# A decoder trunk: the second expert chunk goes into the values' space, W_o runs by column halves, and three orders in the front change

## The diff under test

The first 4,096 columns of `vq` (place A) now take the second expert chunk, as soon as the last product with the values is done and ahead of the second half of W_o; the high parts of the heads move from that space to the end of `qkT`. W_o's products go by column halves: both tiles of half 0, then both of half 1; the residual, its transposes, the router's products and the three-part split of the residual follow that order (`turn`). The three orders in the front: at the start of layer 0 the splits of the first chunk are put between the splits of h, and two matmuls on constants follow the transposes; and in both layers the split of the second half of chunk 7 moves ahead of step 2's work on VectorE.

```diff
@@ chunk_places
-    order, swaps = ["C", 1, 4, "A", 2, 3, 0, 5, "B", "D"], [(), (6,), (5,), (4,), (3,), (2,), (1,), (3, 5), (), ()]
+    order, swaps = ["C", "A", 1, 4, 2, 3, 0, 5, "B", "D"], [(), (1, 6), (2, 5), (4,), (3,), (2,), (1,), (3, 5), (), ()]
...
+def turn(t, h):
+
+    return 2 * h + t
...
-LO_STEP.update({9: (9, 0, 2), 10: (9, 2, 2), 1: (7, 0, 2), 2: (7, 2, 2), 17: (11, 0, 2), 18: (11, 2, 2)})
+LO_STEP.update({9: (9, 0, 2), 10: (9, 2, 2), 1: (7, 0, 2), 17: (11, 0, 2), 18: (11, 2, 2)})
...
-        head_hi = qkf_split[:, 0:8 * T].rearrange("p (c t) -> p c t", c=8)
+        head_hi = qkT_split[:, CHUNK:CHUNK + 8 * T].rearrange("p (c t) -> p c t", c=8)
@@ front_used
-            return wo_psum, l * 4 + (n - W_O + 3)
+            return wo_psum, l * 4 + 2 * (n - W_O + 1)
@@ place_used
                 if m == "A":
-                    return front_used(l, FOX_OUT)
+                    return pv_psum, l * UNITS + UNITS
@@ SyncE, front
-                    if n == W_O:
-                        sp.wait_ge(*place_used(l, 0, 0))
-                        pair_chunk(l, 0, 0)
+                    if n >= W_O:
+                        sp.wait_ge(*place_used(l, 0, n - W_O))
+                        pair_chunk(l, 0, n - W_O)
@@ SyncE, experts
-                        if (p, i) > (0, 0):
+                        if (p, i) > (0, 1):
@@ ScalarE, h of layer 0
                 for b in range(4):
+                    if l == 0 and b >= 2:
+                        split_hi(0, b - 2, 1)
                     act.wait_ge(hT_psum, l * 8 + b + 1)
...
-                for q in range(2 if l else 0, QUARTERS):
+                for q in range(2, QUARTERS):
                     split_hi(0, q, 1)
@@ VectorE, h of layer 0
                     if l:
                         split_lo(0, b, 1)
+                    elif b >= 2:
+                        split_lo(0, b - 2, 1)
...
-                    for q in range(QUARTERS):
+                    for q in range(2, QUARTERS):
                         split_lo(0, q, 1)
@@ VectorE, attention steps
                 for s in range(MAPS + 3):
+                    if s == 2:
+                        split_lo(7, 2, 2)
                     if s < MAPS:
@@ VectorE, after W_o
                 residual(0, 0)
+                residual(1, 0)
+                transposed(0, 0)
+                transposed(1, 0)
                 residual(0, 1)
-                transposed(0, 0)
                 done()
                 square_mean(NORM2, 0)
-                residual(1, 0)
-                transposed(1, 0)
                 residual(1, 1)
@@ TensorE, transposes (after the loop over c)
+                    if l == 0:
+                        for _ in range(2):
+                            group(ps[:, 4, 0:3 * P], [(ident[:, :], mask[:, :])])
@@ TensorE, W_o
                 for g in range(4):
-                    t, h = g // 2, g % 2
+                    t, h = g % 2, g // 2
...
                         if c == KD // 2:
-                            residual_transposes(1, 0)
-                            router_logits(0, 1)
+                            residual_transposes(1, 0) if g == 2 else residual_transposes(0, 1)
+                            if g == 3:
+                                router_logits(1, 0)
...
-                    group3(ps[:, 4 + g, :], list(zip(m, chunk(W_O + h, slice(0, 512)))),
-                           before if t == 0 else midway if g == 3 else None).then_inc(wo_psum, 1)
+                    def both_of(c):
+                        before(c)
+                        midway(c)
+                    group3(ps[:, 4 + 2 * t + h, :], list(zip(m, chunk(W_O + h, slice(0, 512)))),
+                           [before, None, both_of, midway][g]).then_inc(wo_psum, 1)
                     if g == 1:
                         residual_transposes(0, 0)
                     if g == 2:
-                        residual_transposes(0, 1)
                         pe.wait_ge(late_in, 16 * LATE)
                         router_logits(0, 0)
-                router_logits(1, 0)
+                router_logits(0, 1)
                 residual_transposes(1, 1)
                 router_logits(1, 1)
```

More of the change, by code:

```diff
@@ L548, in rest @@
                 def rest(t, h):
-                    pool.wait_ge(x_hi_ready, l * 4 + 2 * t + h + 1)
+                    pool.wait_ge(x_hi_ready, l * 4 + turn(t, h) + 1)
                     pool.tensor_tensor(half_of(x_rest, t, h), half_of_rows(xr, t, h), half_of(x_parts[0], t, h),
@@ L554, in low @@
                 def low(t, h):
-                    pool.wait_ge(x_mid_ready, l * 4 + 2 * t + h + 1)
+                    pool.wait_ge(x_mid_ready, l * 4 + turn(t, h) + 1)
                     pool.tensor_tensor(half_of(x_parts[2], t, h), half_of(x_rest, t, h), half_of(x_parts[1], t, h),
@@ L562, in _ @@
                 rest(0, 0)
+                rest(1, 0)
+                low(0, 0)
                 rest(0, 1)
                 power(NORM2)
-                low(0, 0)
+                low(1, 0)
                 low(0, 1)
-                rest(1, 0)
-                low(1, 0)
                 power(NORM2 + 1)
@@ L711, in x_high @@
                 def x_high(t, h):
-                    act.wait_ge(x_ready, l * 4 + 2 * t + h + 1)
+                    act.wait_ge(x_ready, l * 4 + turn(t, h) + 1)
                     act.activation(half_of(x_parts[0], t, h), half_of_rows(xr, t, h), ACT.Copy).then_inc(x_hi_ready, 1)
                 def x_middle(t, h):
-                    act.wait_ge(x_rest_ready, l * 4 + 2 * t + h + 1)
+                    act.wait_ge(x_rest_ready, l * 4 + turn(t, h) + 1)
                     act.activation(half_of(x_parts[1], t, h), half_of(x_rest, t, h), ACT.Copy).then_inc(x_mid_ready, 1)
+                x_high(0, 0)
+                x_high(1, 0)
+                x_middle(0, 0)
                 for t in range(TT):
-                    x_high(t, 0)
-                    if t:
-                        x_middle(t, 0)
                     x_high(t, 1)
-                    act.wait_ge(hT_psum, l * 8 + 4 + 2 * t + 2)
+                    act.wait_ge(hT_psum, l * 8 + 4 + turn(t, 1) + 1)
                     for c in range(4, 8 - 2 * t):
@@ L729, in _ @@
                     if t == 0:
-                        x_middle(t, 0)
+                        x_middle(1, 0)
                     x_middle(t, 1)
@@ L1080, in residual @@
                 def residual(t, h):
-                    dve.wait_ge(wo_psum, l * 4 + 2 * t + h + 1)
+                    dve.wait_ge(wo_psum, l * 4 + turn(t, h) + 1)
                     xh = xr[:, t, 512 * h:512 * (h + 1)]
@@ L1089, in transposed @@
                     g2 = route_gain[:, at:at + n].unsqueeze(2).broadcast_to([P, n, P])
-                    dve.wait_ge(hT_psum, l * 8 + 4 + 2 * t + h + 1)
+                    dve.wait_ge(hT_psum, l * 8 + 4 + turn(t, h) + 1)
                     dve.tensor_tensor(hT[:, at:at + n, P * t:P * (t + 1)],
@@ L1550, in residual_transposes @@
                 def residual_transposes(t, h):
-                    pe.wait_ge(x_ready, l * 4 + 2 * t + h + 1)
+                    pe.wait_ge(x_ready, l * 4 + turn(t, h) + 1)
                     for c in range(4):
```

## What the kernel has to compute

```python
for l in range(DEPTH):                       # DEPTH = 2
    h = rms_norm(x, ln1_g[l]);  proj = h @ w_in[l]
    qa, ka, va, qf, kf, vf, fz, gz = split(proj)
    # branch A: differential attention (8 maps), branch B: forgetting attention (8 heads)
    ya = merge_heads(rms_norm(oa0 - lam * oa1, subln_g[l])) @ w_diff_out[l]
    yf = merge_heads(of) @ w_fox_out[l]
    g_a, g_f = sigmoid(gz)
    x = x + (g_a * ya + g_f * yf) @ w_o[l]
    h2 = rms_norm(x, ln2_g[l])
    # top-1 of 4 groups, then top-2 of 8 experts in it; 32 experts, FF = 512
    for g in range(4):
        hid = silu(h2 @ w_gate[g]) * (h2 @ w_up[g]) * gate[g]
        out = out + hid @ w_down[g]
    x = x + out
```

## Baseline

| what | value |
|---|---|
| median of 3 runs | 1340.77 us (1336.94 to 1341.7) |
| the profiled execution | 1335.3 us, span 1333.6 us, granted clock 0.989 |
| TensorE (PE) busy | 1272.1 us, 95% |
| VectorE (DVE), ScalarE (ACT), GpSimd (POOL) busy | 503.0, 314.7, 73.7 us |
| DMA | 465.64 MB, mean 349 GB/s |
| expert stage of layer 0 and of layer 1 | from 227 to about 669 us and from 887 to the end |
| chain of waits | PE 74%, DMA 17%, DVE 5% |

### Profiler output for the unedited kernel

One profiled execution on the slowest core, in us unless ns is written; L12 is line 12 of the kernel. 1 busy time (PEld: TensorE's weight loads), 2 busy tenths in 40 slices (PEclk: granted clock), 3 DMA queues, 4 the chain that ended last, 5 costly groups with the idle time before them and its releaser, 6 DMA issues.

```text
span 1333.6 us, 18124 instructions
## 1 busy us (share of the span) xinstructions
PE 1272.1 (95%) x7801; PEld 741.5 (56%) x7801; DVE 503.0 (38%) x1020; ACT 314.7 (24%) x510; POOL 73.7 (6%) x59
## 2 busy tenths in 40 slices
PE   7999998999999999999989999989999999999997
PEld 5788996444444344444368899854444444444342
DVE  6978774122112211112189687642211221112111
ACT  5545542101010100100164556310101010100011
POOL 1410003000000000000024000120000000000000
PEclk9999999999999999999999999999999999999999
DMA  8543559999999999999954335799999999999996
GB/s 258 210 161 126 191 195 401 429 427 427 428 426 428 427 428 428 427 428 425 412 181 178 140 115 190 269 430 428 425 430 425 428 427 428 427 428 427 428 422 262
DMA packets 67015, 465.64 MB, mean 349 GB/s; under 512 B 11090, under 2 KB 12148, under 8 KB 39284
## 3 DMA queue, kind: packets, MB, share of 16 engines
q1 hardware_dynamic: 66000, 464.15, 84.3%
q10 hardware_dynamic: 932, 0.28, 0.1%
HBM read 463.37 MB, written 1.05 MB: 348 GB/s over the span
## 4 chain that ended last, share of the span: by engine, by line
PE 74%; DMA 17%; DVE 5%; DVEq 2%; issue 1%; ACT 1%; POOL 1%; SPq 0%; ACTq 0%
PE ps L1626 38%; PE ps L1333 8%; PE ps L1346 6%; DMA ring<-in_w_exp_up_dram 6%; PE ps L1348 6%; PE ps L1347 6%; DMA vq<-in_w_exp_gate_dram 5%; DMA ring<-in_w_exp_gate_dram 5%; PE ps L1723 4%; PE ps L1696 2%; DMA ring<-in_w_in_dram 1%; DVE ring_split L832 1%; PE ps L1683 1%; POOL rstd L545 1%; DVEq L979 1%
## 5 line engine op out<-in xcount | busy, mean ns | idle before, releaser
L1626 PE MATMUL ps<-ring,qkd 128*64 128x512 f32 x1216 | 346.8, 600 | 10.2 <-DMA vq<-in_w_exp_gate_dram 4.4
L1626 PEld LDWEIGHTS ps<-ring,qkd 128*64 128x64 f32 x1216 | 110.0, 138 | 156.1 <-issue 155.8
L1346 PE MATMUL ps<-ring_split 128*128 128x256 f32 (+1 forms) x448 | 152.6, 341 | 11.8 <-DVE ring_split L832 9.8
L1626 PE MATMUL ps<-ring,qkT 128*64 128x512 f32 x512 | 155.8, 595 | 0.0
L1347 PE MATMUL ps<-ring_split 128*128 128x256 f32 (+1 forms) x448 | 147.9, 330 | 0.0
L1348 PE MATMUL ps<-ring_split 128*128 128x256 f32 (+1 forms) x448 | 147.8, 330 | 0.0
L832 DVE TENSOR_TENSOR ring_split<-ring,ring_split 128x2048 fp32r<-128x2048 f32 (+1 forms) x64 | 128.0, 2021 | 6.0 <-ACT ring_split L611 5.8
L1221 DVE SCALAR_TENSOR_TENSOR qkT_split<-ps,slot_gate,qkd_split 128x512 fp32r<-128x512 f32 x64 | 48.0, 751 | 206.2 <-ACT qkd_split L744 206.2
L1187 DVE TENSOR_TENSOR pick<-slot_no,place 128x128 bf16<-128x128 f32 x64 | 15.8, 288 | 255.3 <-PE ps L1333 255.1
L1203 DVE SCALAR_TENSOR_TENSOR qkT<-ps,slot_rstd,qkT 128x512 f32<-128x512 f32 x32 | 36.1, 1129 | 191.6 <-PE ps L1626 191.6
L611 ACT ACTIVATE ring_split<-ring 128x2048 fp32r<-128x2048 f32 (+1 forms) x64 | 106.5, 1697 | 5.3 <-DMA ring<-in_w_in_dram 5.3
(11 more groups left out here) (272 smaller groups left out, 1803.7 us busy)
## 6 DMA issues: line engine op xcount, KB each, us to landing
ring<-in_w_exp_down_dram SPq DMA_DIRECT2D x40, 2048.0 KB, 31.4
ring<-in_w_exp_gate_dram SPq DMA_DIRECT2D x38, 2048.0 KB, 26.1
ring<-in_w_exp_up_dram SPq DMA_DIRECT2D x38, 2048.0 KB, 32.4
ring<-in_w_in_dram SPq DMA_DIRECT2D x19, 2048.0 KB, 7.9
qkT<-in_w_exp_gate_dram SPq DMA_DIRECT2D x8, 2048.0 KB, 27.5
vq<-in_w_exp_up_dram SPq DMA_DIRECT2D x8, 2048.0 KB, 24.7
gT<-in_w_exp_up_dram SPq DMA_DIRECT2D x6, 2048.0 KB, 21.9
xr_hT<-in_w_exp_up_dram SPq DMA_DIRECT2D x6, 2048.0 KB, 26.4
```

Of the source, the lines that this page charges most:

```text
L1346: mm(out_ap, a_hi, b_hi, start=(i == 0), stop=False)
L1626: last = mm(ps[half, bank, :], a[:, half], b[e], start=(i == 0), stop=(i == len(parts) - 1))
```

## Expected

The prediction took the weight stream to bound each layer's expert stage. It summed 2 x (1.6 from the stream + 0.9 from the moved split) = 5.0 us, so 1340.8 - 5.0 = 1335.8 us, range 1330 to 1341.

## Timing with the edit

Run time stayed within half a per cent, down by 0.3%.

| | before | after |
|---|---|---|
| median of 19 runs | 1340.28 us (1336.94 to 1342.32) | 1336.36 us (1332.67 to 1339.35) |
| ratio, 95% interval | | 0.997 (0.9962 to 0.9978): 4.0 us less, 2.9 to 5.1 |
| the profiled execution | 1335.3 us, span 1333.6 | 1332.67 us, span 1330.9 |

What follows compares the result with a forecast made beforehand.

Steps and rivals of the forecast that it cites:

- The expert stage is bound by the stream: Expert stage of each layer: the weight stream moves 427 GB/s without a break from 460 to 560 us; PE waits for chunks.
- The second chunk's own transfer, 4.9 us: Expert stream: the second chunk moves into idle queue ahead, leaving 4.9 us less to carry later; claimed not to be the gain.
- the backlog at the end of W_o: Queue at the end of W_o: backlog until about 216.3 us goes, so the next chunk starts near 214.7, 1.6 us per layer.
- Each layer gains 1.6: Expert stage: the earlier stream start shortens each layer by 1.6 us; the rest becomes idle queue.
- the strongest way to the other side: Second round: place 1's up chunk is released 3.5 us later; if the queue is dry, layers lose 3.5, gain 2.5: 1342.8 us.
- The moved split gives 0.9 us per layer: Attention steps: the 2.28 us split, put ahead, fills DVE's 1.10 us idle time; gain about 0.9 us per layer.
- The reordered start of layer 0 brings nothing: Start of layer 0: reorder and extra matmuls gain nothing; DVE waits 4.68 us for ScalarE's split of the second projection chunk.

## Looking back

### Why the prediction held, and where it was wrong

The main cause of the 4.0 us (2.9 to 5.1), as far as the runs tell, is neither of the two parts that the title names first. It is one of the three orders in the front: VectorE's split of the second half of chunk 7, moved ahead of attention step 2. It acts twice: it fills idle time of VectorE, 0.74 us per layer in the traces, and it shortens a wait of TensorE from 2.0 to 1.3 us. After the wait of 2.0 us the granted clock fell to 0.5, the 1.2 GHz level, in 3 of 8 layers seen, at 1.5 us each; after that of 1.3 us in none of 6. The moved split alone took 5.2 us (3.4 to 7.1) off the kernel before; with the split put back, the changed kernel was only 1.5 us (0 to 3.1) faster than the one before. Filling that wait with products of constants, which shortens nothing else, took 2.1 (0.9 to 3.4). W_o by column halves starts the expert stream about 1.4 us earlier per layer, of which the expert stages of the two traces kept 0.5 and 1.0. The three parts, 1.5 + 2.1 + 1.5, make 5.1, at the upper edge of what was timed. The runs don't share it out more finely: column halves alone took 3.4 us (1.5 to 5.2), and that and the moved split's 5.2 don't add up to the change.

- **The expert stage is bound by the stream.** Held: 427 GB/s from 460 to 560 us before and after, with TensorE at 92 and 93 us of 100.
- **The second chunk's own transfer, 4.9 us, isn't the gain.** Held, and shown: with the values' space alone the kernel took 1342.3 us beside 1340.6 (ratio 0.9996 to 1.0017). The queue stood empty from about 200 to 206 us instead, until the next place came free.
- **What counts is the backlog at the end of W_o: 1.6 us per layer.** The start was right: the lead was 1.5 us in layer 0. With column halves alone the kernel took 3.4 us less (1.5 to 5.2), and its stream's own lead of 1.3 us at 237.5 was 1.5 at 640.
- **Each layer gains 1.6.** This step failed in layer 0: the expert stages became 0.5 and 1.0 us shorter. What the prediction named as the strongest way to the other side, that place 1 is refilled half an up phase later in the second round and the queue may be dry by then, at 3.5 us per layer, came true in part: place 1's refill went out at 237.69 instead of 234.08, the queue fell to 315 GB/s from 237.5 to 240, and 0.9 us of lead was lost, about a quarter of what was feared. Place A's refill stood behind place 1's in the issue order; with A's refill ahead, that stretch moved 426 GB/s. The order alone didn't do it. Of the four traced layers with column halves and this order, the queue dipped in the two where a clock that was lower for longer behind W_o brought place 1 25.4 us after the end of W_o, and not in the two where it came after 24.7.
- **The moved split gives 0.9 us per layer.** Right in its mechanism, mis-sized: 0.74 per front, in part since VectorE still waited 0.27 us for ScalarE's half of the split. And only half of what the step does was seen: the prediction priced VectorE's idle time, and put nothing for TensorE's wait on the other side of the same split.
- **The reordered start of layer 0 brings nothing.** Held in the traces: TensorE's first projection began at 11.64 us instead of 13.61, and VectorE's first square of it at 31.26 instead of 31.44, with TensorE's first instruction 0.5 us earlier in that execution. In the six other traces that square began at 31.38 and 31.79 us with the reordered start and at 31.40 to 32.12 without. No run tried it alone.

So 5.0 us forecast and 4.0 timed agree in part by luck, with two errors that offset each other: the stages' gain was taken 1.1 us too high in one layer and 0.6 in the other, and the clock, worth about 2, wasn't in the sum.

On the clock, the traces show when it fell and what it cost; the same 2.0 us wait, in the same kernel, left it alone in one layer and not in the other. The Trainium skill, TensorE: Matmul & The Clock Gate, section What's actually happening, says that a monitor of the engine's activity gates the clock to half, and that it runs freely rather than from the start of the kernel, so that the point of change shifts from run to run. By that, one execution may pay and the next not, and the traces agree: 3 of 8.

### What to carry to other kernels

A chunk that is loaded earlier moves a bound stream only if the place that the stream waits for next comes free earlier too; find that release first, then count the backlog in front of it. When places are handed out in a new order, follow each one through its second round, since where refills are issued in a fixed order one late release holds back a place that may be free. And price a wait of TensorE of some 2 us at more than its length: here it cost a further 1.5 us in some of the executions, which a single pair of traces can miss altogether.

### What the runs showed of the hardware

- After a wait of TensorE of 2.0 us, between stretches of full work, the granted clock fell to 0.5 in 3 of 8 layers. With 1.89 us of that wait filled it fell in neither of two, and with a wait of 1.31 us in its place in none of six.
- The same happens at the tail of an expert stage, in 4 of the 8 traces, and it is worth 1.7 us there. Behind a short wait the last pair's 32 products took 8.78 us in the kernel with the values' space alone and 7.09 in the changed kernel, with the same idle time ahead:

```profile
659.65 8.78 PE L1696 MATMUL ps<-ring,qkT 128*64 128x512 f32 x32 [0.69 <-ACT qkT L741]
```

```profile
657.82 7.09 PE L1713 MATMUL ps<-ring,qkT 128*64 128x512 f32 x32 [0.69 <-ACT qkT L748]
```

- From the end of W_o to the first pair's products TensorE is short of work, and the clock fell to 0.5 there in most traces (not in layer 0 of the kernel before, nor in that of the changed kernel with the split put back). The stream being the bound, most of these cost nothing that can be seen. In the changed kernel the fall lasted from 215 to 222 us in layer 0 and from about 874 to 877 in layer 1; place 1 came free 0.7 us later after the end of W_o in the first, and only there did the queue dip. With the split put back it was the other way round: full clock in layer 0 and no dip, half clock from 876 to 882 us in layer 1 and a dip to 334 GB/s. That is four layers of two kernels; no run changed that clock and nothing else.
